# Decoder step on eight cores: a smaller DMA scratch, eight weight slots for both head pairs, 512-column value matmuls, and pooling inputs loaded earlier

### What is the reference?

```python
h = _rmsnorm(x, g_pre_mix)
proj = h @ w_in
u_pool, q, k, v, o_pre, i_pre, f_pre, gate_pre = jnp.split(proj, split_idx, axis=-1)
# mixer A: trailing means over windows 2, 4, 8, 16, divided by min(pos + 1, w), minus the token,
# then one 256x256 matrix per group of 256 channels
a, new_buf = _pool_mix(u_pool, pool_buf, start_pos, w_pool_grp, s_pool)
# mixer B: mLSTM in chunks, 4 heads, q and k 256 wide, v 512 wide
hm, C, n, m = _mlstm(q, k, v, ig, lf, C0, n0, m0)
bm = jax.nn.sigmoid(o_pre) * _rmsnorm(hm, g_head).reshape(B, S, -1)
merged = g_a * (a @ w_pa) + g_b * (bm @ w_pb)
x = x + _rmsnorm(merged @ w_out, g_post_mix)
# then SwiGLU and a gated per-layer input embedding
```

### What does the change do?

- The program is built with a DMA scratch of 4096 bytes, and the kernel's SBUF array grows by 12288 bytes. The ring gets 8 slots in both pairs; 4 are filled ahead of the second pair.
- Value weights are laid out as blocks of 512 output columns; a head's weights are four slots (4 of the 16 feature blocks in each). Values are computed as one 512-column tile per 128 tokens, the prefix state as two 512-column tiles.
- Pooling weights get six slots, four of them filled at the start of the second pair's prompt loop.
- `posh` is loaded and `icnt` made in the front; the first two extension tiles (`ext`, the carried pooling rows) are issued before the pooling blocks.

```diff
-SBUF_BYTES = 212800
+END0 = 212800
+SBUF_BYTES = END0 + 12288
-    nc = bass.Bass("TRN2", target_bir_lowering=False)
+    nc = bass.Bass("TRN2", target_bir_lowering=False, dynamic_dma_scratch_size=4096)
...
+        ring_at = (ring_at, ring_at[0:7] + [o_R3])
+        L.ring_q = [[A.view(a, [128, 16, 128], BF16) for a in at_] for at_ in ring_at]
+        L.ring_v = [[A.view(a, [128, 4, 512], BF16) for a in at_] for at_ in ring_at]
...
-        L.wur = [L.ring[0]] + [UB.alloc([128, 16, 128], BF16) for _ in range(2)]
+        L.wur = L.ring_q[1][0:4] + [UB.alloc([128, 16, 128], BF16) for _ in range(2)]
...
 # TensorE, projections
-                for t3 in range(3):
-                    free_bank(j)
-                    b_ = bank(banks[j % nb])
-                    for t_ in range(3):
-                        tt = t3 * 3 + t_
-                        n = 128 if tt < 8 else 64
-                        c0 = HALO + tt * 128
-                        for kc in range(16):
-                            ins = pe.matmul(b_[0:n, t_ * 128:(t_ + 1) * 128], L.hT[:, kc, c0:c0 + n], w[:, kc, :],
-                                            start=kc == 0, stop=kc == 15)
+        for a in range(2):
+            h = pair * 2 + a
+            wv = [L.ring_v[pair][(4 + 4 * a + kc // 4) % NRING][:, kc % 4, :] for kc in range(16)]
+            for tt in range(9):
+                n = 128 if tt < 8 else 64
+                c0 = HALO + tt * 128
+                free_bank(j)
+                for kc in range(16):
+                    if tt == 0 and kc % 4 == 0:
+                        i = 4 + 4 * a + kc // 4
+                        pe.wait_ge(*at("ring%d" % (i % NRING), pair, i))
+                    ins = pe.matmul(bank(banks[j % nb])[0:n, :], L.hT[:, kc, c0:c0 + n], wv[kc], start=kc == 0, stop=kc == 15)
...
+            for dc in range(2):
+                free_bank(j)
+                for b in range(16):
...
+                    ins = pe.matmul(bank(banks[j % nb]), ms, wv[b], start=b == 0, stop=b == 15)
...
 # GpSimd
-            if pair == 0 and i == 0:
+            if pair == 0 and i == 3:
                 pool.wait_ge(*at("front_pe", "nZ"))
                 pool.wait_ge(*at("front_dve", "halo"))
...
-            if i + nr < 12:
+            if i + NRING < 12:
                 pool.wait_ge(*at("proj_pe", pair, PROJ_LAST[i]))
-                ring_load(pair, i + nr)
+                ring_load(pair, i + NRING)
...
-    u_load(0)
+    for k in range(4):
+        u_load(k)
...
 # VectorE: the wait for posh and the eight icnt operations move from the pooling
 # blocks to the end of the front
 # SyncE
-    sp.dma_start(out=flat(L.icnt)[:, 0:HALO], in_=L.posh.partition_broadcast(128)...
+    sp.wait_ge(*at("step_pe", 1, "kv", 15))
+    sp.wait_ge(*at("sample_dve", 3, "qn"))
+    ext_load(3)
+    ext_load(2)
```

More of the change, by code:

```diff
@@ L139, with proj_by_act @@
 DN_LAST = [DN_SEQ.index((15, c)) for c in range(3)]
[L140 to L144, removed]
+NRING = 8
+NWU = 6
+NPROJ = 34
+PROJ_LAST = [3 * i + 2 if i < 4 else 22 + 11 * ((i - 4) // 4) for i in range(12)]
+def proj_by_act(j):
+    if j < 12:
+        return j % 2 == 0
+    a, t = (j - 12) // 11, (j - 12) % 11
+    return t < 9 and (9 * a + t) % 2 == 0
+PROJ_EVAC = [("proj_act" if proj_by_act(j) else "proj_dve", j) for j in range(NPROJ)]
 U_EVAC = []
@@ L194, in __init__ @@
         L.wq_t = din("wq_t", [8, 128, 2048])
-        L.wv_t = din("wv_t", [16, 128, 2048])
+        L.wv_t = din("wv_t", [4, 128, 8192])
         L.wo_t = din("wo_t", [4, 128, 8192])
@@ L310, in __init__ @@
         o_misc_end = LB.p
-        L.ring = [A.view(o_END - (i + 1) * 4096, [128, 16, 128], BF16) for i in range(8)]
+        ring_at = [o_END - (i + 1) * 4096 for i in range(NRING)]
         L.nfree = (o_END - o_misc_end) // 4096
-        L.nring = ((8, (o_END - o_samp_end) // 4096))
-        L.nring = (8, min(8, L.nring[1]))
-        assert L.nfree >= 1 and L.nring[1] >= 3
+        assert L.nfree == 4 and ring_at[6] >= o_samp_end and ring_at[2] >= END0
+        ring_at = (ring_at, ring_at[0:7] + [o_R3])
+        L.ring_q = [[A.view(a, [128, 16, 128], BF16) for a in at_] for at_ in ring_at]
+        L.ring_v = [[A.view(a, [128, 4, 512], BF16) for a in at_] for at_ in ring_at]
         UB = Bump(A, o_R2, o_R5)
-        L.wur = [L.ring[0]] + [UB.alloc([128, 16, 128], BF16) for _ in range(2)]
+        L.wur = L.ring_q[1][0:4] + [UB.alloc([128, 16, 128], BF16) for _ in range(2)]
         L.wpl = UB.alloc([128, 8, 256], BF16)
@@ L368, in __init__ @@
         L.usc = unit(a_cs + 8192)
-        wd_at = [SBUF_BYTES - 11264, a_wo, a_wo + 11264, a_wo + 22528]
+        wd_at = [END0 - 11264, a_wo, a_wo + 11264, a_wo + 22528]
         assert a_cs + 8192 + UNIT <= wd_at[0]
@@ L403, in q_or_v @@
             return L.wq_t[(pair * 2 + i // 2) * 2 + i % 2]
-        return L.wv_t[(pair * 2 + (i - 4) // 4) * 4 + (i - 4) % 4]
+        return L.wv_t[pair * 2 + (i - 4) // 4][:, (i % 4) * 2048:(i % 4 + 1) * 2048]
     def dram_pair(L, d, c, q):
@@ L636, in projections @@
     def projections(pair, banks, side):
-        nr = L.nring[pair]
         nb = len(banks)
@@ L651, in free_bank @@
                 pe.wait_ge(*at(name, pair, event))
[L653 to L657, removed]
-                    free_bank(j)
-                    for kc in range(16):
-                        ins = pe.matmul(bank(banks[j % nb], n), w[:, kc, :], L.hT[:, kc, HALO + t0:HALO + t0 + n],
-                                        start=kc == 0, stop=kc == 15)
[L662 to L669, removed]
-                for t3 in range(3):
-                    free_bank(j)
-                    b_ = bank(banks[j % nb])
-                    for t_ in range(3):
-                        tt = t3 * 3 + t_
-                        n = 128 if tt < 8 else 64
-                        c0 = HALO + tt * 128
-                        for kc in range(16):
-                            ins = pe.matmul(b_[0:n, t_ * 128:(t_ + 1) * 128], L.hT[:, kc, c0:c0 + n], w[:, kc, :],
[L679 to L683, removed]
-                free_bank(j)
[L685 to L692, removed]
@@ new lines, in projections @@
+        for i in range(4):
+            w = L.ring_q[pair][i]
+            pe.wait_ge(*at("ring%d" % i, pair, i))
+            for t0, n in CH:
+                free_bank(j)
+                for kc in range(16):
+                    ins = pe.matmul(bank(banks[j % nb], n), w[:, kc, :], L.hT[:, kc, HALO + t0:HALO + t0 + n],
+                                    start=kc == 0, stop=kc == 15)
+                ins.then_inc(*up("proj_pe", pair, j))
+                if pair == 1 and j == 0:
+                    to_features(0, 15)
+                j += 1
+                if side:
+                    side.tick()
@@ new lines, in projections @@
+        for a in range(2):
[5 more added lines that the diff above has]
+                free_bank(j)
+                for kc in range(16):
+                    if tt == 0 and kc % 4 == 0:
+                        i = 4 + 4 * a + kc // 4
+                        pe.wait_ge(*at("ring%d" % (i % NRING), pair, i))
+                    ins = pe.matmul(bank(banks[j % nb])[0:n, :], L.hT[:, kc, c0:c0 + n], wv[kc], start=kc == 0, stop=kc == 15)
+                ins.then_inc(*up("proj_pe", pair, j))
+                j += 1
+                if side:
+                    side.tick()
+            for dc in range(2):
+                free_bank(j)
+                for b in range(16):
+                    if pair == 0 or b >= 8:
+                        ms = L.HnM[:, b, h * 2 + dc, :]
+                    else:
+                        ms = L.HnM[:, 8 + b, (h - 2) * 2 + dc, :]
+                    ins = pe.matmul(bank(banks[j % nb]), ms, wv[b], start=b == 0, stop=b == 15)
@@ L789, in pe_program @@
     prompt(0, side)
-    side.rate = 12.0 / 42
+    side.rate = 12.0 / 32
     projections(1, (0, 1, 2, 4), side)
@@ L796, in pe_program @@
     prompt(1, side)
-    ub = (0, 1, 3, 4)
+    ub = (0, 1, 4, 3)
     nu = 0
@@ L804, in free_u @@
         elif nu == 2:
+            pe.wait_ge(*at("step_dve", 1, "bm", 15))
+        elif nu == 3:
             pe.wait_ge(*at("step_act", 1, "bmT", 15))
@@ L827, in pe_program @@
     for k, c in enumerate(U_ORDER):
-        pe.wait_ge(*at("wu%d" % (k % 3), k))
+        pe.wait_ge(*at("wu%d" % (k % NWU), k))
         for t0 in (0, 368, 736):
@@ L831, in pe_program @@
             for kc in range(16):
-                ins = pe.matmul(bank(ub[nu % 4], 368), L.wur[k % 3][:, kc, :], L.hT[:, kc, t0:t0 + 368],
+                ins = pe.matmul(bank(ub[nu % 4], 368), L.wur[k % NWU][:, kc, :], L.hT[:, kc, t0:t0 + 368],
                                 start=kc == 0, stop=kc == 15)
             ins.then_inc(*up("pool_pe", "bank", nu))
-            if nu == 0:
+            if nu == 1:
                 to_features(1, 15)
@@ L1152, in projections @@
         j = 0
[L1153 to L1179, removed]
+        for i in range(4):
+            for t0, n in CH:
```

(124 more changed lines are left out.)

### What did one profiled run look like?

How to read it: one execution, slowest core, us unless ns; L and a number is a source line. 1 busy time by engine, 2 the same in 40 slices (tenths; PEclk the granted TensorE clock), 3 DMA queues, 4 the chain that set the end, 5 groups by cost and what they waited for, 6 DMA issues and landing times.

```text
span 2487.5 us, 45553 instructions; the slowest of 8 cores (2464.2 to 2487.5 us)
## 1 busy us (share of the span) xinstructions
PE 2380.8 (96%) x18175; PEld 1493.1 (60%) x18175; DVE 890.5 (36%) x1757; ACT 513.4 (21%) x926; POOL 234.4 (9%) x415
## 2 busy tenths in 40 slices
PE   5999999899879999999997999999999999999999
PEld 4755885696445444444664666666665666666555
DVE  3542126215463111111356544444443410001653
ACT  5321025104312111111354200011100111111421
POOL 2010015213520000000000000000000000000000
PEclk9999999999989999999998999999999999999999
DMA  9331723791683345463476688788778744443863
GB/s 233 112 57 22 111 36 44 115 162 20 108 138 75 60 85 98 80 105 62 86 163 151 145 185 182 175 187 181 181 183 174 192 92 86 82 83 96 203 140 89
DMA packets 104209, 297.14 MB, mean 119 GB/s; under 512 B 10114, under 2 KB 43522, under 8 KB 90626
## 3 DMA queue, kind: packets, MB, share of 16 engines
q0 software_dynamic: 41296, 172.05, 42.2%
q1 hardware_dynamic: 56498, 111.00, 13.9%
q10 hardware_dynamic: 6208, 11.18, 1.2%
HBM read 400.98 MB, written 56.85 MB: 184 GB/s over the span
## 4 chain that ended last, share of the span: by engine, by line
PE 86%; DMA 8%; DVE 3%; issue 2%; ACT 1%; POOL 0%; DVEq 0%; SPq 0%; ACTq 0%; POOLq 0%
PE ps L946 25%; PE ps L975 12%; PE ps L678 5%; PE ps L858 5%; PE ps L870 5%; PE ps L863 5%; PE ps L734 4%; PE ps L998 4%; PE ps L908 3%; PE ps L548 2%; PE ps L875 2%; PE ps L521 2%; PE ps L660 2%; DMA big<-sC 2%; PE ps L432 2%
## 5 line engine op out<-in xcount | busy, mean ns | idle before, releaser
L946 PE MATMUL ps<-big 128*128 128x368 bf16 (+1 forms) x4224 | 661.7, 317 | 0.0
L946 PEld LDWEIGHTS ps<-big 128*128 128x128 bf16 x4224 | 414.1, 98 | 245.8 <-issue 2.6
L975 PE MATMUL ps<-big 128*128 128x368 bf16 (+1 forms) x2112 | 324.9, 317 | 0.0
L975 PEld LDWEIGHTS ps<-big 128*128 128x128 bf16 x2112 | 206.6, 98 | 118.2 <-issue 0.4
L1340 ACT ACTIVATE big<-big 128x352 f32<-128x352 f32 (+1 forms) x132 | 66.6, 504 | 561.9 <-DVE big L1949 561.8
L1951 DVE TENSOR_TENSOR big<-ps,big 128x352 f32<-128x352 f32 (+1 forms) x132 | 70.5, 534 | 216.7 <-PE ps L946 216.7
L678 PE MATMUL ps<-big 128*128 128x128 bf16 (+1 forms) x2304 | 134.4, 219 | 1.6 <-issue 1.6
L1826 DVE TENSOR_TENSOR big<-big,ps 128x512 f32<-128x512 f32 (+1 forms) x48 | 25.5, 532 | 303.6 <-PE ps L870 303.6
L678 PEld LDWEIGHTS ps<-big 128*128 128x128 bf16 (+1 forms) x2304 | 129.9, 99 | 4.1 <-issue 2.0
L998 PE MATMUL ps<-big 128*128 128x368 bf16 (+1 forms) x768 | 129.5, 322 | 2.9 <-ACT big L1355 2.9
L858 PE MATMUL ps<-big 128*128 128x512 bf16 (+1 forms) x768 | 125.8, 317 | 1.2 <-ACT big L1243 1.2
(11 more groups left out here) (300 smaller groups left out, 2545.2 us busy)
## 6 DMA issues: line engine op xcount, KB each, us to landing
big<-wgu_t POOLq DMA_DIRECT2D x44, 1024.0 KB, 12.1
big<-sC SPq DMA_DIRECT2D x64, 512.0 KB, 6.1
CS<-big SPq DMA_DIRECT2D x64, 512.0 KB, 7.6
big<-wmg_t POOLq DMA_DIRECT2D x16, 1792.0 KB, 12.8
big<-wdn_t POOLq DMA_DIRECT2D x16, 1408.0 KB, 10.7
big<-sC POOLq DMA_DIRECT2D x64, 256.0 KB, 6.4
big<-wpg_t POOLq DMA_DIRECT2D x16, 576.0 KB, 10.9
big<-x POOLq DMA_DIRECT2D x8, 1024.0 KB, 22.3
```

What stands on the lines that cost most here:

```text
L946: ins = pe.matmul(bank(bb + half, n), w[:, 16 * half + kc, :], L.h2T[:, kc, t0:t0 + n], start=kc == 0, stop=kc == 15)
L975: ins = pe.matmul(bank(it % 6, n), L.wdt[b % 4][:, kc, :], L.actc[c][:, kc, :], start=kc == 0, stop=kc == 43)
```

### What were the times without the change?

| | |
|---|---|
| time before, median of 3 runs | 2484.05 us (2481.22 to 2738.66) |
| span of the profiled execution, slowest core (core 4) | 2487.5 us |
| spans of the eight cores | 2464.2 to 2487.5 us |
| granted TensorE clock, median of each die | 0.987, 0.986 |
| TensorE busy | 2380.8 us, 96% |
| VectorE, ScalarE, GpSimd busy | 890.5, 513.4, 234.4 us |
| chain that ended last | TensorE 86%, DMA 8%, VectorE 3%, issue 2%, ScalarE 1% |
| L678, value matmuls | 2304 of 128 columns, 134.4 us busy |
| L692, prefix-state matmuls | 512 of 128 columns, 31.5 us busy |

### What was expected?

TensorE was taken to bound the changed stretch (busy 96% of the span). Gains of 9 + 10 + 9.5 + 13 = 41.5 us, less 5 us, gave 2447 us, range 2436 to 2467.

### What happened to the run time?

New time over old: 0.9927, so faster.

The kernel took 2469.43 us (median; before, timed beside it, 2484.28 us). The ratio is 0.9927, with an interval of 0.9908 to 0.9947: 0.73% or 18 us faster (13 to 23 us by the interval), against a forecast of 2447 us. The two medians are only 15 us apart because they take in executions in which the cores of one die ran longer at a lower clock, which the ratio leaves out.

What follows compares the result with a forecast made beforehand.

Steps and rivals of the forecast that it cites:

- The pooling blocks: Stage after the prompt loops: about 9.5 us from pooling-weight loads and 13 us from the ScalarE wait, before 5 us taken off.
- Value and prefix-state matmuls at 512 columns: Both pairs' value and prefix parts: 352 wide matmuls take 75.9 us instead of 80.4 us; gain 4.5 us per pair, 9 us.
- Four slots filled ahead of the second pair: Second pair's query weights: removes 8.06 us of idle TensorE and about 2 us of lower clock; 10 us in the sum.
- The positions now come in the front and the extension tiles first: 10.8 us and some 2 us of clock.: Pooling blocks: the 10.81 us wait for ScalarE, traced to VectorE waiting for positions, goes; 13 us in the sum.
- Six slots and four early loads take out about 9.5 us.: Pooling weights: removes a 7.24 us wait and a first group of 4.91 instead of 2.65 us; about 9.5 us.
- The strongest way to no gain, GpSimd blocked by the smaller scratch: GpSimd's DMA issues block on descriptor space, small steps and weight loads come late; new waits of 40 us or more, 2490 us.
- The deduction of 5 us for VectorE's means: Taken off because VectorE pooling (about 9 us per widest-window block) stands closer behind TensorE, and another transfer may end last.

### Why was the prediction wrong?

The direction was right, the size was not: 37 us were forecast and 18 us measured. Most of the gain came from the projections of the two pairs of heads, as forecast (18.9 us in the mean of the cores, forecast 19). The pooling blocks, forecast to give 17.5 us, gave 3.6 us, because new waits for VectorE (12.4 us) and for sampled states (6.2 us) stood where the old ones had been taken out.

**Value and prefix-state matmuls at 512 columns: right.** I forecast 4.5 us per pair, from 57.4 and 55.9 ns per 128-column and 215.6 ns per 512-column matmul. In the first pair, where TensorE waits for no weights before or after, the projections went from 111.2 to 107.3 us, 3.9 us. A 512-column one costs 217.3 ns, so four narrow ones (229.6 ns) cost about as much as a wide one: only some 5% was to be had. The Trainium skill, page "TensorE: Matmul & The Clock Gate", section "Back-to-back issue gap", gives an isolated gap of N / 2.4 + 2.5 ns; the estimate by it is 55.8 ns for 128 columns and 215.8 ns for 512, and the traces agree within 3%. The same section has a sustained 81 and 131 ns for the two; these traces show 57 ns (before) and 217 ns (with the change) in rows of 144 matmuls, and the measurement decides.

**Four slots filled ahead of the second pair: right.** I forecast 10 us here, besides 4.5 us for the wide matmuls. The second pair's projections went from 130.5 to 115.5 us, 15.0 us, and the wait of 4.1 to 8.5 us for query weights is gone on all cores.

**The pooling blocks: wrong, and this is the miss.** I forecast 22.5 us less 5 us; measured 3.6 us (102.2 to 98.6 us from the first `u` matmul to the first merge matmul, called the stage here, in the mean of the cores). Both failed steps have the same form: I took a wait out, and did not look at what the same engine needed next and when that would land.

1. *"The positions now come in the front and the extension tiles first: 10.8 us and some 2 us of clock."* The wait for the positions covered another of the same length, for the first extension tile (the carried pooling rows that the window means need). On core 0 both were issued 3.5 us after the start of the stage, the positions before the change and the tile with it, and landed 14.6 and 16.5 us later. In the mean of the cores VectorE could go on 19.1 us after the start of the stage before the change and 20.1 us with it. Behind the tile came 9.2 us of window means, and behind those the normaliser of a sampled head, for which TensorE waits: 12.4 us, where the wait taken out had been 9.5 us (both means of the cores). With the load of the positions put back in its old place the stage took 4.9 us more, not 13. With 1.5 MB of pooling and mix weights issued behind the tile instead of ahead of it, the tile landed in 10 instead of 16.5 to 19 us, TensorE's wait fell to 5.4 us, and the stage took 92.5 us.

2. *"Six slots and four early loads take out about 9.5 us."* The pooling weight's wait went, as said. But in the trace of before (core 4) that weight had been issued right behind the 1.8 MB of merge weights, which took 21.0 us to land, and with the change these stood ahead of two units of sampled states: TensorE waited 4.6 to 8.0 us for those, and on core 0 the group behind that wait took 4.43 instead of 2.65 us. With the merge weights issued one block later, and nothing else changed, that wait was gone on six cores and at most 1.6 us on two, and the stage took 90.7 us, 7.9 us less than with the change as it is.

The main cause of the shortfall is thus the order in which work is issued around the pooling blocks: large loads that are needed later ahead of small ones that are needed now, and on VectorE 9.2 us of window means, which wait for such a load, ahead of a short step that TensorE waits for. With four moves at once (the weights and the merge weights issued later, the store of the pooling state ahead of the next extension load, the sampled head's step ahead of the means) the stage took 82.6 us and the kernel 2449.19 us, a ratio of 0.9854 (0.9821 to 0.9887), which is 36 us. That is near the 37 us of the forecast, but by moves that the forecast did not have. Of the four moves the store did least (97.7 us alone). How much of the 16.0 us each of the four gives beside the others was not measured.

Single moves do not add up. The sampled head's step put ahead of the means took away the 12.4 us wait and gave 3.1 us, because the waits for sampled states grew from 6.2 to 15.2 us: an engine that is let go asks for its next data sooner.

On the queues: the Trainium skill, page "DMA: Bandwidth & Descriptors", section "Issuing engines are not separate DMA queues", says that transfers started by different engines run on the same 16 DMA engines and interleave. The trace agrees: tiles issued by SyncE took 16.5 to 19.1 us beside GpSimd's weights and 10 us without them.

**The strongest way to no gain, GpSimd blocked by the smaller scratch: did not happen.** The issue of a gate or up weight takes 529 ns before and after, two loads of a sampled unit 1.5 us, and the prompt loops 90 us. No kernel was run with the scratch alone changed, so a small effect stays open.

**The deduction of 5 us for VectorE's means: hardly any such wait was seen.** TensorE waits for the means at the mixes on no core with the change, and on none with all four moves; with the sampled head's step put ahead of the means alone it waited 1.9 us at most. With those the stage came to 82.6 us, where 102.2 less 22.5 us would be 79.7; what is left there is 5.4 us of waits for sampled states.

**What stays open.** The stages give 22.5 us in the mean of the cores and the timed runs 18 us on the slowest; the interval of the timed runs (13 to 23 us) takes in both. Behind the pooling blocks the time varies by core: the FFN's gate and up part took 692.7 to 704.9 us before and 691.2 to 700.6 us after, with a wait for VectorE at its start that with the change is 9.5 us on one core and 19.0 us on the slowest. Whether this scatter makes the difference was not tested.

### What carries over to other kernels?

When a wait for a transfer is taken away, list what else that engine needs next and when it lands; if the DMA share is near 1.00, as it was here, the next one in line can be as late as the first. Look also at when a load is issued in time, and not at its place in the program. Then look at what was issued ahead of it in the same stretch: here a 1.8 MB load that was needed tens of microseconds later cost the loads behind it 7.9 us of the stage. Small steps that another engine waits for belong ahead of long ones that wait for data.

### What was not expected of the hardware?

- After a wait of 12.4 us the granted clock was 0.51 in the next stretch, and 16 matmuls of 368 columns took 5.07 us instead of 2.65; after a wait of 6.6 us they took 4.43 us. A wait of this kind so costs about 2 us more than it shows.
- 320 KB with 2560 bytes per partition took 10 us to land beside the sampled states and up to 19 us with 1.5 MB more in flight, though the stretch moved 169 GB/s, and one a little later in the same stage 220 GB/s.
- The load of the positions, which fills only 16 numbers per partition, took 14.6 us to land at the start of the pooling blocks of the kernel before, and 4.5 us in the front of the kernel with the change (core 0). A small load was nearly as late there as the 320 KB tile.

Two stretches of core 0 with the change that these points draw on:

```profile
708.00:714.00 6.00, 0.00 (x0) 0.00 (x0) 2.87 (x7) 0.11 (x1) 0.39 (x1) 0.78 1.15 220
714.50:718.90 4.40, 4.40 (x28) 2.30 (x25) 0.00 (x0) 0.00 (x0) 0.00 (x0) 0.59 0.09 15
```

The first of these rows is TensorE's wait for sampled states with the DMA engines full, the second the stretch behind it, at a clock of 0.59 and with almost nothing left to move.
